# Recurrence of a hybrid trunk: VectorE's order, the bank of the key norms, and where dense blocks stand

## The edit

Key norms are written to bank 5 and no longer to bank 6, so the low-rank products no longer wait until VectorE has read the norms; in their place the last chunk's wait for the bonus of the chunk before moves there. On VectorE key norms and unknowns of half 0 stand ahead of the evictions of point 0, the state add of half 0 ahead of the sum of level 0, and the eviction of point 5 ahead of the sum of level 2. The tuples spread the same number of blocks over the points in another way.

```diff
--- before.py
+++ after.py
@@ -152,10 +152,10 @@
     return u + 1 if u < FIRST["own"] else u + 1 - N_OWN
 
 
-STEPS_PRE = (1, 1, 2, 1, 1, 2, 1, 2, 1, 1, 1, 2, 0)
-THREE_UNITS = (1, 1, 2, 4, 2, 3, 3, 3, 0, 1, 1, 3, 0)
-FOUR_UNITS = (1, 3, 4, 4, 4, 4, 4, 3, 0, 1, 1, 3, 0)
-STEPS_OWN = {0: (0, 2, 2, 1, 1, 2, 1, 2, 1, 1, 1, 2, 0), 3: FOUR_UNITS, 4: THREE_UNITS, 5: THREE_UNITS, 6: THREE_UNITS, 7: FOUR_UNITS}
+STEPS_PRE = (1, 1, 2, 1, 1, 2, 1, 1, 1, 1, 1, 2, 1)
+THREE_UNITS = (2, 2, 2, 2, 2, 3, 3, 2, 1, 1, 1, 1, 2)
+FOUR_UNITS = (3, 2, 3, 0, 3, 2, 3, 3, 2, 3, 0, 4, 4)
+STEPS_OWN = {0: (0, 2, 2, 1, 1, 2, 1, 1, 1, 1, 1, 2, 1), 3: FOUR_UNITS, 4: THREE_UNITS, 5: THREE_UNITS, 6: THREE_UNITS, 7: FOUR_UNITS}
 DENSE_BODIES = NT
 LAST_BODY_OWN = 4
 
@@ -820,7 +820,7 @@
         def key_norms_pe(t, e):
             prep_act.wait(t, e, "sq")
             for p in range(4):
-                m = nc.tensor.matmul(PS[:, B_PREP, 2 * p:2 * p + 2], T6[:, p], blk[:, 0:P:RH], start=True, stop=True)
+                m = nc.tensor.matmul(PS[:, B_N[1], 2 * p:2 * p + 2], T6[:, p], blk[:, 0:P:RH], start=True, stop=True)
             prep_pe.done(m, e, "n2")
 
         def low_rank_banks(e):
@@ -828,7 +828,10 @@
 
         def low_rank_pe(t, e):
 
-            prep_dve.wait(t, e, "max")
+            if e == 0:
+                prep_dve.wait(t, e, "max")
+            if e > LATE:
+                bon_dve.wait(t, e - 1, "bon")
             t.wait_ge(lora_act, e * P // HALF + 1)
             for p in range(4):
                 for i, b in enumerate(low_rank_banks(e)):
@@ -887,9 +890,9 @@
 
             now = KN[:, e % 3]
             prep_pe.wait(dve, e, "n2")
-            nc.vector.tensor_scalar(now[:, 0:8:2], PS[:, B_PREP, 0:8:2], 1e-24, None, ALU.max)
+            nc.vector.tensor_scalar(now[:, 0:8:2], PS[:, B_N[1], 0:8:2], 1e-24, None, ALU.max)
             for part in two:
-                m = nc.vector.tensor_scalar(now[half_rows(1 - part), 1:8:2], PS[half_rows(part), B_PREP, 1:8:2], 1e-24, None,
+                m = nc.vector.tensor_scalar(now[half_rows(1 - part), 1:8:2], PS[half_rows(part), B_N[1], 1:8:2], 1e-24, None,
                                             ALU.max)
             prep_dve.done(m, e, "max")
             prep_dve.wait(dve, e, "max")
@@ -1192,8 +1195,6 @@
                            start=True, stop=True)
                 out_pe.done(m, c, "gate")
             if early_keys(e):
-                if e >= LATE:
-                    bon_dve.wait(t, e, "bon")
                 key_norms_pe(t, e + 1)
             if inv:
                 dense_pe(t, n, 12)
@@ -1322,20 +1323,17 @@
 
             if n == 0:
                 dve.wait_ge(blocks_zero, 2)
-            dense_dve(dve, n, (0,))
             if prep:
                 inverse_norms_dve(dve, e)
             if state:
                 unknowns(0)
+            dense_dve(dve, n, (0,))
             if n == NT:
                 sp.upto(PHASE1)
+            if state:
+                state_add(0, "half")
             dense_dve(dve, n, (1,))
-            if state:
-                if inv:
-                    level_sum(0)
-                    level_transpose(0)
-                state_add(0, "half")
-            elif inv:
+            if inv:
                 level_sum(0)
                 level_transpose(0)
             if n == NT:
@@ -1366,10 +1364,10 @@
             dense_dve(dve, n, (4,))
             if inv:
                 dense_splits(sp, n, 3)
+            dense_dve(dve, n, (5,))
+            if inv:
                 level_sum(2)
                 level_transpose(2)
-            dense_dve(dve, n, (5,))
-            if inv:
                 masked("m", MTRB, B_M)
             if c == NT - 1:
                 mixed_dve(dve, two)
```

## What the kernel has to compute

```python
def rwkv7_scan(r, w, k, v, a, b):
    def step(state, inp):
        r_t, w_t, k_t, v_t, a_t, b_t = inp
        sa = jnp.einsum("bhvk,bhk->bhv", state, a_t)
        state = (state * w_t[:, :, None, :] + sa[..., None] * b_t[:, :, None, :]
                 + v_t[..., None] * k_t[:, :, None, :])
        return state, jnp.einsum("bhvk,bhk->bhv", state, r_t)
...
w = -jax.nn.softplus(-(w0 + jnp.tanh(w_lr) @ w_decay2)) - 0.5
a = jax.nn.sigmoid(a0 + a_lr @ w_aaa2)
kk = hs(k * k_k)
kk = kk / jnp.maximum(jnp.linalg.norm(kk, axis=-1, keepdims=True), 1e-12)
k = k * (1.0 + (a - 1.0) * k_a)
out = rwkv7_scan(r_h, hs(decay), k_h, v_h, -kk, kk * a_h)
```

## The kernel as it stood

| what | value |
|---|---|
| time, median of 3 runs | 757.17 us (756.14 to 759.76) |
| the profiled execution: time, span | 755.61 us, 754.1 us |
| spans of the 8 cores | 747.8 to 754.1 us |
| TensorE busy | 669.8 us (89%) |
| VectorE busy | 499.4 us (66%) |
| ScalarE busy | 408.3 us (54%) |
| GpSimd busy | 168.6 us (22%) |
| chain that ended last | TensorE 75%, VectorE 10%, issue 7%, ScalarE 3%, DMA 3% |

### One profiled run, no edit

How to read it: one execution, slowest core, us unless ns; L and a number is a source line. 1 busy time by engine, 2 the same in 40 slices (tenths; PEclk the granted TensorE clock), 3 DMA queues, 4 the chain that set the end, 5 groups by cost and what they waited for, 6 DMA issues and landing times.

```text
span 754.1 us, 25137 instructions; the slowest of 8 cores (747.8 to 754.1 us)
## 1 busy us (share of the span) xinstructions
PE 669.8 (89%) x10074; PEld 578.4 (77%) x10074; DVE 499.4 (66%) x798; ACT 408.3 (54%) x774; POOL 168.6 (22%) x187
## 2 busy tenths in 40 slices
PE   4979989898989888988797899999999876899998
PEld 3858867676777676777686899999999863677886
DVE  4583847584746555646254689887677784689996
ACT  5566435443434333433052468776555665698874
POOL 0120013243433103223221133221000633012200
PEclk9999999999999989889996799999999995999999
DMA  8621201121111111111216257777777792589991
GB/s 237 223 83 56 88 27 40 49 77 32 32 59 60 44 47 39 51 32 60 86 44 225 75 171 258 231 238 234 232 234 232 235 332 79 186 254 324 344 328 73
DMA packets 32530, 108.41 MB, mean 144 GB/s; under 512 B 3456, under 2 KB 5760, under 8 KB 32416
## 3 DMA queue, kind: packets, MB, share of 16 engines
q1 hardware_dynamic: 32352, 106.71, 44.1%
q0 software_dynamic: 64, 0.10, 0.0%
HBM read 106.17 MB, written 0.52 MB: 141 GB/s over the span
## 4 chain that ended last, share of the span: by engine, by line
PE 75%; DVE 10%; issue 7%; ACT 3%; DMA 3%; DVEq 1%; POOL 0%; ACTq 0%; SPq 0%; POOLq 0%
PE ps L430 13%; PE ps L2038 13%; PE ps L670 7%; PE ps L432 6%; PE ps L972 6%; PE ps L468 5%; PE ps L667 5%; DMA w_raw<-weights 3%; DVE w_lo L403 2%; PE ps L1033 2%; PE ps L1006 2%; PE ps L446 2%; PE ps L1011 1%; PE ps L836 1%; PE ps L998 1%
## 5 line engine op out<-in xcount | busy, mean ns | idle before, releaser
L403 DVE TENSOR_TENSOR w_lo<-w_raw,w_hi 128x1024 fp32r<-128x1024 f32 x172 | 216.2, 1269 | 54.7 <-ACT w_hi L398 51.2
L398 ACT CAST w_hi<-w_raw 128x1024 fp32r<-128x1024 f32 x172 | 179.9, 1048 | 63.4 <-PE ps L432 21.6
L430 PE MATMUL ps<-h,w_hi 128*128 128x384 f32 (+1 forms) x296 | 83.7, 360 | 0.0
L432 PE MATMUL ps<-h,w_lo 128*128 128x192 f32 (+1 forms) x296 | 73.0, 247 | 0.0
L430 PE MATMUL ps<-hidden,w_hi 128*128 128x384 f32 x256 | 72.9, 359 | 0.0
L670 PE MATMUL ps<-own_x,w_own 128*128 128x196 f32 x272 | 62.5, 362 | 4.0 <-issue 2.9
L432 PE MATMUL ps<-hidden,w_lo 128*128 128x192 f32 x256 | 64.1, 250 | 0.0
L1208 ACT COPY diag_y<-ps 128x256 f32<-128x256 f32 x32 | 11.9, 372 | 91.7 <-PE ps L972 91.7
L468 PE MATMUL ps<-h_first_half,w_hi 128*128 128x512 f32 x144 | 48.8, 422 | 11.8 <-DVE h_first_half L508 11.2
L432 PEld LDWEIGHTS ps<-h,w_lo 128*128 128x128 f32 x296 | 57.6, 195 | 0.0
L430 PEld LDWEIGHTS ps<-h,w_hi 128*128 128x128 f32 x296 | 56.6, 191 | 0.1
(11 more groups left out here) (302 smaller groups left out, 1461.8 us busy)
## 6 DMA issues: line engine op xcount, KB each, us to landing
w_raw<-weights SPq DMA_DIRECT2D x172, 512.0 KB, 5.0
w_own<-weights SPq DMA_DIRECT2D x17, 512.0 KB, 3.4
x_first_half<-xw SPq DMA_DIRECT2D x4, 512.0 KB, 9.2
x_second_half<-xw SPq DMA_DIRECT2D x4, 512.0 KB, 14.2
own_x<-xw SPq DMA_DIRECT2D x2, 392.0 KB, 4.3
residual<-xw SPq DMA_DIRECT2D x1, 768.0 KB, 8.2
constants<-consts SPq DMA_DIRECT2D x1, 704.0 KB, 13.7
lora_w<-lora SPq DMA_DIRECT2D x1, 512.0 KB, 11.8
```

Source lines behind the costliest of these rows:

```text
L398: nc.scalar.copy(WH[slot][:, :], WR[raw][:, :]).then_inc(w_hi, 1)
L403: nc.vector.tensor_tensor(WL[slot][:, :], WR[raw][:, :], WH[slot][:, :].bitcast(F32), ALU.subtract).then_inc(w_lo, 1)
L430: nc.tensor.matmul(pair, WH[slot][:, w], both(k), start=first and k == 0, stop=False, skip_group_check=True)
L432: m = nc.tensor.matmul(acc_hi(a, n), WL[slot][:, w], both(k)[:, 0], start=False, stop=last and k == KD - 1, skip_group_check=True)
```

## A guess before measuring

The prediction took TensorE to bound the recurrence, with its idle time as what can be won. Its terms, 10 + 3.5 + 3 - 4 = 12.5 us, led to about 744.5 us; it expected 745 us, range 737 to 755.

## Timing with the edit

New time over old: 0.9688, so faster.

The changed kernel takes 733.41 us (median of 4, 731.16 to 737.41) against 758.14 us before (median of 4); the ratio is 0.9688, with a 95% interval of 0.9625 to 0.9751. That is 24 to 25 us, twice the 12.5 us that were forecast, and outside the forecast range of 737 to 755 us. In some executions the cores of one die show a lower clock and take some per cent longer; every ratio in this document is of the other executions, of which the kernel with the state add moved alone has two and each other changed kernel at least three.

What follows compares the result with a forecast made beforehand.

Steps and rivals of the forecast that it cites:

- The half state: Second z product's wait, 11.6 us in 8 waits; with the state add first, 10 us of it counted as gain.
- what could be won was taken to be TensorE's idle time alone: Recurrence, 220:260: TensorE busy 34.67 of 40 us, its arithmetic unchanged; only its idle, some 5 us in 40, winnable.
- The key norms: Low-rank products' wait for the norms in their bank, 3.9 us; another bank and earlier read remove about 3.5 us.
- The eviction ahead of level 2: Point 5: next dense unit waits 3.6 us for its eviction behind level 2's sum and transpose; turning the order gains about 3 us.
- The cost of thinner pieces of dense work: One more dense-to-small switch per body, 3 us over eight bodies, plus some 1 us from FOUR_UNITS at points 3 and 10.
- The way to the other side: Evictions and state adds ahead of level sums delay the inverse chain: 24 us lost for 17 won, about 764 us; rated low.
- That the later stages pass the gain on: After the recurrence: loads limit nothing, so later stages should start earlier by the whole gain.

## Afterwards

### Why the prediction was right in direction and too small by half

The main cause of the measured 24 to 25 us is one edit: VectorE adds the half state before it sums and transposes level 0 of the inverse. Alone it made the kernel before 17.7 us faster (ratio 0.9766); taken out of the changed kernel it gave back some 15 us (0.9891 of the kernel before, against 0.9688).

**The half state, forecast at 10 us: the wait was right, its price was wrong, at 17.7 us.** TensorE's second z product needs the half state and stood still for its add, some 1.6 us in most bodies and 11.6 us in all, because VectorE works its queue in order and had put two operations of the inverse ahead of it. The Trainium skill, "PSUM — Partial Sum Buffer", section "Engine vs sequencer instructions", calls VectorE's queue strictly first in, first out; the trace agrees: the state sums were done near 208.8 us, VectorE stood idle 3.52 us for the level product before it began the sum at 210.86, and the add started only at 211.75. With the add first the wait fell to 0.2 us. The step that failed is that a wait was priced at its own length: what could be won was taken to be TensorE's idle time alone, with its arithmetic at a constant speed, although the profile before showed a granted clock of 0.96 in 220 to 260 us. With the state add first and nothing else changed, the seven bodies took 242.9 us in place of 261.8 us (mean of the eight cores of each profiled execution); of these 18.9 us, 12.4 were idle time of TensorE and 6.5 were busy time on the same matmuls.

In one body the difference can be read directly. After the 1.61 us stall that ended at 246.98 us and the z product behind it, TensorE's next four groups took 5.35 us, and 3.95 us in the kernel without it; the stretch behind them ran at a granted clock of 0.83 (part of the time at 1.2 GHz of its 2.4) for 26.8 us, against 1.00 and 21.9 us. This body shows the effect at its largest; three of the seven ran on at 1.00 behind the same stall. The proof is a kernel that only filled the stalls with useless matmuls: the half state's users started no sooner, since the filling of 2.05 us outlasts the stall, and still it ran 6.2 us faster than the kernel before (ratio 0.9918, interval 0.9878 to 0.9958), with a mean clock in the bodies of 0.986 against 0.956, and without its filling TensorE was busy some 6 us less. The way back shows the same: with the state add put back into the changed kernel the clock of the bodies fell from 0.985 to 0.960. 11.6 us of waits and about 6 us of clock make the 17.7 us.

The Trainium skill, "TensorE: Matmul & The Clock Gate", section "A second HAM failure mode: psum-queue depth-cycling", tells of another kernel, of bf16 matmuls, in which frequent short idle times between groups of matmuls, not a wait for a DMA, make the clock swing between its two levels. The trace agrees: before, with stalls of 1.6 us, the seven bodies of the slowest core ran at 1.00, 0.96, 1.00, 0.88, 0.94, 0.87 and 1.00, and after the change on the same core all ran at 1.00 but one, at 0.95.

**The key norms, forecast at 3.5 us: 6.9 us (ratio 0.9909 with their new bank alone).** The low-rank products waited for VectorE to read the norms out of their bank, and no longer do. The waits were counted from 110 us on, which showed three of 3.9 us in all. A fourth, of 3.1 us at 101 us, lay just ahead of that window; counted from 95 us the waits are 7.0 us. About half came back as 3.5 us of waits before the state sums, which leaves 3.5 us of idle time removed. The interval of 0.9865 to 0.9954, 3.5 to 10.2 us, includes this, so it is not shown that the gain is larger than the idle time; the mean clock of the bodies was 0.956 with the new bank as before.

**The eviction ahead of level 2, forecast at 3 us: not seen as time.** The dense unit's 3.6 us of waits for its eviction are gone in the profile after. But the new order and the bank together, with the old tuples, gave 0.9701, and the state add and the bank, each alone, multiply to 0.9677. That leaves a loss of 0.24% for this reordering and the one at point 0, within a joint uncertainty of some 0.6%, or 5 us. A gain of 3 us is thus at the edge of what the runs allow; the two were not run by themselves.

**The cost of thinner pieces of dense work, forecast at 4 us: it is there in the bodies, and a gain that the forecast had no term for pays it back.** The new tuples alone made the seven bodies 4.2 us longer (266.0 against 261.8 us), and on top of the new order and bank 6.2 us longer (245.6 against 239.4 us). In both cases they made the last body shorter, by 3.6 and 3.7 us, as its mean granted clock rose from 0.73 to 0.89 and from 0.75 to 0.90 and, on every core, a gap of 2.2 to 3.3 us in it was gone, in which TensorE waited for nothing that the profile shows. In the whole kernel nothing is left: 1.0019 (0.9976 to 1.0061) for the tuples alone, and with the new order 0.9688 with them and 0.9701 without. Four blocks of body 7 now stand at its point 12, right ahead of the last body, where there were none; that this is what raised the clock is likely and not shown. Another rival, by which the spread of the dense blocks covers the waits, falls: with the tuples alone the half state's wait stayed at 11.6 us.

**The way to the other side, a delayed inverse chain for about 764 us, did not happen.** Behind the state add the sum of level 0 comes one add of 0.42 us later at most, and in the body looked at not at all, since VectorE still waited 1.19 us for the level product. But TensorE now waits 4.7 us for VectorE's unknowns, of which 3.5 us came with the new bank alone, and meets more issue time before level products: 12.6 us in the mean of the eight cores after, 5.8 us before. Most of that came with the tuples, as the new order and bank without them had 6.8 us. Why it arises stays open.

**That the later stages pass the gain on held**: on core 5 they took 327.3 us after and 327.0 us before, on core 2 328.5 and 327.6 us.

### What to carry to other kernels

Put each queue in the order in which the bounding engine will ask for the results, not in the order in which they belong together: one move of one small add was worth 2.3%. Price a stall of TensorE at its length plus the slower work behind it, here about 1.5 times its length over all bodies (17.7 us for 11.6 us), though not behind each single stall, and look at the granted clock of the stretch before you call a body bound by its arithmetic. Look at the parts when a total does not move: the new tuples cost 4.2 us in the bodies and won 3.6 us behind them. Count waits over the whole stretch that repeats, its first body included.

### What was not expected of the hardware

Stalls of some 1.6 us, one in a body of some 37 us in which TensorE was busy 87% of the time, were enough to keep the mean granted clock of the bodies at 0.956; without them it was 0.986. The tuples moved the clock of the last body, from 0.73 to 0.89, though they only put four dense blocks ahead of it. Useless matmuls in those stalls paid for themselves: seven fillings of 2.05 us made the kernel 6.2 us faster.
